# Merge transposes in the bank of the heads, and a wider spacing of norm, row transposes and router

## The diff under test

The merge transposes are written into bank 5 or 6, the bank whose heads have just been read, instead of bank 7. They no longer take a turn at the side bank and have two semaphores of their own: `merged_turned` (transposes done) and `merged_read` (read by VectorE). The next tile's head products into that bank wait for `merged_read` where they waited for `heads_read`. The norm of a tile's rows moves from slot 33 to 34, `normed` from 34 to 35, the second row transposes from 35 to 36, the router from 36 and 37 to 38 and 39, and the list grows by two slots. `next_norm_0` moves from 66 to 67. The function `group` returns its second argument, so `unit_at(k)` is `k % 16`, and the renamed items (`_a` and `_b` become `_0` and `_1`) stand where they stood; `sink_1` does nothing.

```diff
+def group(i, half):
+    return half
+def unit_at(k):
+    i, r = divmod(k, 16)
+    return 8 * group(i, r // 8) + r % 8
...
-AFTER += [(33, "norm"), (34, "normed"), (34, "turn_0"), (35, "turn_1"), (36, "router_0"), (37, "router_1")]
+AFTER += [(34, "norm"), (34, "turn_0"), (35, "normed"), (36, "turn_1"), (38, "router_0"), (39, "router_1")]
...
-NEXT = [(66, "next_norm_0"), (68, "next_turn_0"), (70, "next_mod_0"), (74, "next_lo_0"), (75, "next_norm_1"), (77, "next_turn_1"),
+NEXT = [(67, "next_norm_0"), (68, "next_turn_0"), (70, "next_mod_0"), (74, "next_lo_0"), (75, "next_norm_1"), (77, "next_turn_1"),
...
-SIDE_ITEMS = ("merged_0", "merged_1", "out_03", "out_13", "turn_0", "turn_1", "router_1")
+SIDE_ITEMS = ("out_03", "out_13", "turn_0", "turn_1", "router_1")
...
# ScalarE, merged_0 and merged_1
-                        act.wait_ge(side_free, len(SIDE) * it + SIDE[kind, i])
+                        act.wait_ge(merged_read, 8 * it + 2 * i + half + 1)
...
# VectorE, heads_0 and heads_1
-                            dve.wait_ge(side_full, len(SIDE) * it + SIDE["merged_0" if a else "merged_1", i - 1])
+                            dve.wait_ge(merged_turned, 8 * it + 2 * i - 1 + group(i - 1, g))
...
# VectorE, merged_0 and merged_1
-                        dve.wait_ge(side_full, len(SIDE) * it + SIDE[kind, i])
+                        dve.wait_ge(merged_turned, 8 * it + 2 * i + half + 1)
...
-                        dve.tensor_tensor(hT[0][:, 4 * half:4 * half + 4, :], bank[7][:, :].rearrange("p (a b) -> p a b", a=4),
-                                          bc(rows_t[:, R_GGRP + 4 * half:R_GGRP + 4 * half + 4], P), ALU.mult)\
-                            .then_inc(side_free, 1)
+                        dve.tensor_tensor(hT[0][:, at:at + 4, :], bank[5 + half][:, :].rearrange("p (a b) -> p a b", a=4),
+                                          bc(rows_t[:, R_GGRP + at:R_GGRP + at + 4], P), ALU.mult)\
+                            .then_inc(merged_read, 1)
...
# TensorE, products of probabilities and values
                             if m % 8 == 1 and m >= 16:
-                                pe.wait_ge(heads_read, 8 * it + m // 8 - 1)
+                                pe.wait_ge(merged_read, 8 * it + m // 8 - 1)
...
# TensorE, merged_0 and merged_1
-                        side_turn(i)
                         pe.wait_ge(merged, 8 * it + 2 * i + 1 + half)
                         for a in range(4):
-                            o = 512 * half + P * a
-                            ins = pe.transpose(bank[7][:, a * P:(a + 1) * P], og[:, o:o + P], ident)
-                        ins.then_inc(side_full, 1)
-                        side += 1
+                            o = 512 * group(i, half) + P * a
+                            ins = pe.transpose(bank[5 + half][:, a * P:(a + 1) * P], og[:, o:o + P], ident)
+                        ins.then_inc(merged_turned, 1)
```

More of the change, by code:

```diff
@@ L54, in keys @@
     return 0, TILES
-AFTER = [(8, "sink"), (11, "lift_a"), (12, "back_a"), (13, "heads_a"), (14, "scale_a"), (17, "merged_0"), (18, "split_0"),
-         (19, "lift_b"), (20, "back_b"), (21, "heads_b"), (22, "scale_b"), (24, "merged_1"), (25, "split_1")]
+AFTER = [(8, "sink_0"), (11, "lift_0"), (12, "back_0"), (13, "heads_0"), (14, "scale_0"), (16, "sink_1"), (17, "merged_0"), (18, "split_0"),
+         (19, "lift_1"), (20, "back_1"), (21, "heads_1"), (22, "scale_1"), (24, "merged_1"), (25, "split_1")]
 AFTER += [(25 + 4 * half + quarter, f"out_{half}{quarter}") for half in range(2) for quarter in range(4)]
-AFTER += [(33, "norm"), (34, "normed"), (34, "turn_0"), (35, "turn_1"), (36, "router_0"), (37, "router_1")]
+AFTER += [(34, "norm"), (34, "turn_0"), (35, "normed"), (36, "turn_1"), (38, "router_0"), (39, "router_1")]
 SLOTS = 16 * (TILES - 1) + AFTER[-1][0] + 1
-NEXT = [(66, "next_norm_0"), (68, "next_turn_0"), (70, "next_mod_0"), (74, "next_lo_0"), (75, "next_norm_1"), (77, "next_turn_1"),
+NEXT = [(67, "next_norm_0"), (68, "next_turn_0"), (70, "next_mod_0"), (74, "next_lo_0"), (75, "next_norm_1"), (77, "next_turn_1"),
         (81, "next_00"), (82, "next_01"), (83, "next_10"), (83, "next_mod_1"), (83, "next_hi_2"), (84, "next_hi_3"), (84, "next_lo_2"),
@@ L260, in trunk @@
         side_full, side_free = sem("side_full"), sem("side_free")
+        merged_turned, merged_read = sem("merged_turned"), sem("merged_read")
         out_hi, out_lo = sem("out_hi"), [sem("out_lo0"), sem("out_lo1")]
@@ L385, in attend @@
                 for kind, i, k in schedule(s):
-                    if kind in ("heads_a", "next_norm_0", "next_norm_1"):
+                    if kind in ("next_norm_0", "next_norm_1"):
                         powers(0, 1)
-                    if kind == "heads_b":
-                        powers(1, 2)
+                    if kind in ("heads_0", "heads_1"):
+                        powers(*((0, 1), (1, 2))[group(i, int(kind[-1]))])
                     if kind == "norm":
@@ L554, in attend @@
                         if k < UNITS:
-                            u = k % 16
+                            u = unit_at(k)
                             grp, st = unit(u)[0], u
@@ L565, in attend @@
                         if 0 <= m < UNITS and m % 2 == 0:
-                            n = keys(m // 16, m % 16)[1] * P
+                            n = keys(m // 16, unit_at(m))[1] * P
                             act.wait_ge(p_turned, UNITS * it + m + 1)
@@ L570, in attend @@
                             act.activation(pbuf[:, 3, 0:n], bank[3][:, 0:n], ACT.Copy).then_inc(pt_by_s, 1)
-                    if kind == "sink":
+                    if kind in ("sink_0", "sink_1") and group(i, int(kind[-1])) == 0:
                         act.wait_ge(sink_arg, TILES * it + i + 1)
@@ L575, in attend @@
                         spread_gate(6)
-                    if kind in ("lift_a", "lift_b"):
-                        half = "ab".index(kind[-1])
+                    if kind in ("lift_0", "lift_1"):
+                        half = int(kind[-1])
                         act.wait_ge(pv_done, UNITS // 2 * it + 8 * i + 4 * half + 4)
@@ L584, in attend @@
                         half = int(kind[-1])
-                        act.wait_ge(side_free, len(SIDE) * it + SIDE[kind, i])
+                        act.wait_ge(merged_read, 8 * it + 2 * i + half + 1)
                         if i:
                             act.wait_ge(side_full, len(SIDE) * it + SIDE["out_13", i - 1])
-                        part_h = slice(4 * half, 4 * half + 4)
+                        part_h = slice(4 * group(i, half), 4 * group(i, half) + 4)
                         act.activation(merged_hi[:, part_h, :], hT[0][:, part_h, :], ACT.Copy).then_inc(merged_hi_ready, 1)
@@ L879, in attend @@
                         dve.wait_ge(merged_hi_ready, 8 * it + 2 * i + half + 1)
-                        m = hT[0][:, 4 * half:4 * half + 4, :]
-                        dve.tensor_tensor(merged_lo[:, 4 * half:4 * half + 4, :], m, full(merged_hi[:, 4 * half:4 * half + 4, :]),
+                        part_h = slice(4 * group(i, half), 4 * group(i, half) + 4)
+                        dve.tensor_tensor(merged_lo[:, part_h, :], hT[0][:, part_h, :], full(merged_hi[:, part_h, :]),
                                           ALU.subtract)\
@@ L893, in attend @@
                         dve.tensor_copy(shift[:, :], bank[7][:, 0:EXPERTS]).then_inc(side_free, 1)
-                    if kind == "sink":
-                        dve.wait_ge(biased, UNITS * it + 16 * i + 8)
+                    if kind in ("sink_0", "sink_1") and group(i, int(kind[-1])) == 0:
+                        dve.wait_ge(biased, UNITS * it + 16 * i + 8 * int(kind[-1]) + 8)
                         dve.tensor_tensor(stat[:, 16:24], smin[:, i % 2, 0:8], sinks[:, :], ALU.add).then_inc(sink_arg, 1)
-                    if kind in ("heads_a", "heads_b"):
-                        a = kind == "heads_a"
-                        half = 0 if a else 1
+                    if kind in ("heads_0", "heads_1"):
+                        half = int(kind[-1])
+                        g = group(i, half)
@@ L901, in attend @@
                         dve.wait_ge(probs_ready, UNITS * it + 16 * i + 8 * half + 8)
-                        if a:
+                        if g == 0:
                             dve.wait_ge(sink_exp, TILES * it + i + 1)
                             chain.add(dve.tensor_tensor(ssum[:, i % 2, 0:8], ssum[:, i % 2, 0:8], stat[:, 16:24], ALU.add))
-                        chain.add(dve.reciprocal(rinv[:, 8 * half:8 * half + 8], ssum[:, i % 2, 8 * half:8 * half + 8]))
+                        chain.add(dve.reciprocal(rinv[:, 8 * g:8 * g + 8], ssum[:, i % 2, 8 * g:8 * g + 8]))
@@ L906, in attend @@
                         dve.wait_ge(back, 8 * it + 2 * i + half + 1)
-                        if a and i == 0:
+                        if i == 0 and half == 0:
                             dve.wait_ge(gate_turned, it + layer + 1)
```

(54 more changed lines are left out.)

## The program it belongs to

```python
hn = rmsnorm(x, g_mix) * (1 + sc1) + sh1
proj = jnp.dot(hn, w_in)
oa = window_sink_attention(rope(qa), rope(ka), va, sink)        # 8 heads, 128-wide window
ob = dense_block_attention(axial_rope(norm(qb)), axial_rope(norm(kb)), vb)   # 4 heads
oc = neighbourhood_attention(qc, kc, vc, rpb)                   # 4 heads, 8 x 16 window
merged = concatenate([rmsnorm(oa, g), rmsnorm(ob, g), rmsnorm(oc, g)])
x = x + gt1 * jnp.dot(merged, w_out)
hn = rmsnorm(x, g_ffn) * (1 + sc2) + sh2
aff = softmax(jnp.dot(hn, w_router))
gate, idx = lax.top_k(aff.T, cap)                               # per expert
x = x + gt2 * scatter_add(idx, gate * swiglu(take(hn, idx)))    # w_gate, w_up, w_down
```

## Where the time went without the edit

| what | value |
|---|---|
| median of three runs | 2576.0 us |
| profiled execution, own time | 2574.36 us |
| its span | 2572.6 us |
| TensorE matmuls busy | 2323.6 us (90%) |
| VectorE busy | 1769.0 us (69%) |
| ScalarE busy | 1492.3 us (58%) |
| chain that ended last, TensorE's share | 80% |
| chain that ended last, VectorE's share | 8% |

### Profiler output for the unedited kernel

One profiled execution on the slowest core, in us unless ns is written; L12 is line 12 of the kernel. 1 busy time (PEld: TensorE's weight loads), 2 busy tenths in 40 slices (PEclk: granted clock), 3 DMA queues, 4 the chain that ended last, 5 costly groups with the idle time before them and its releaser, 6 DMA issues.

```text
span 2572.6 us, 32676 instructions
## 1 busy us (share of the span) xinstructions
PE 2323.6 (90%) x11898; PEld 1702.1 (66%) x11898; DVE 1769.0 (69%) x2820; ACT 1492.3 (58%) x2653; POOL 503.5 (20%) x198
## 2 busy tenths in 40 slices
PE   5899889989589999999979989899984999999994
PEld 2556666656468888888736666565663888888883
DVE  1437645475479999999824575537546899999995
ACT  0326423354278888888613453325424888898884
POOL 0000000000013444433300000000000234443333
PEclk8899989999789999999979999899996999999997
DMA  9503112200469999999990300303005999999995
GB/s 402 231 1 132 50 56 88 110 38 18 164 263 384 384 397 383 394 384 387 373 414 28 131 26 34 135 1 132 17 34 226 363 385 390 390 393 387 381 379 194
DMA packets 54287, 583.91 MB, mean 227 GB/s; under 512 B 6095, under 2 KB 6095, under 8 KB 22865
## 3 DMA queue, kind: packets, MB, share of 16 engines
q1 hardware_dynamic: 36288, 514.87, 48.8%
q0 software_dynamic: 14384, 54.36, 7.1%
q10 hardware_dynamic: 3456, 12.58, 1.3%
HBM read 544.04 MB, written 39.85 MB: 227 GB/s over the span
## 4 chain that ended last, share of the span: by engine, by line
PE 80%; DVE 8%; DMA 7%; issue 3%; ACT 2%; POOL 1%; ACTq 0%; SPq 0%; POOLq 0%; DVEq 0%
PE bank L1406 9%; PE bank L1407 9%; PE bank L1408 9%; PE bank L1188 8%; PE bank L1419 5%; PE bank L1421 5%; PE bank L1420 5%; DMA ring<-in_w_ada 4%; PE bank L1263 3%; PE bank L1280 3%; PE bank L1293 3%; PE bank L1325 3%; PE bank L1326 2%; PE bank L1327 2%; PE bank L1184 2%
## 5 line engine op out<-in xcount | busy, mean ns | idle before, releaser
L1021 DVE TENSOR_TENSOR ring_r<-ring,w_hi 128x1024 fp32r<-128x1024 f32 x768 | 885.5, 1218 | 9.4 <-ACT w_hi L622 9.4
L622 ACT ACTIVATE w_hi<-ring 128x1024 fp32r<-128x1024 f32 x768 | 738.0, 1047 | 0.0
L1408 PE MATMUL bank<-w_hi,x_lo 128*128 128x512 f32 x1024 | 403.5, 394 | 0.0
L367 POOL TENSOR_TENSOR stat<-stat,neg_half 128x1 f32<-128x1 f32 (+2 forms) x88 | 67.6, 768 | 1037.6 <-DVE stat L924 509.9
L562 ACT ACTIVATE pbuf<-pbuf,smin 128x256 f32<-128x256 f32 (+2 forms) x192 | 117.5, 612 | 260.6 <-DVE smin L844 256.6
L420 POOL DMA_INDIRECT residual<-nat,idx_t x16 | 156.3, 9770 | 401.6 <-DVE nat L1052 401.6
L1188 PE MATMUL bank<-ring,hT 128*128 128x512 f32 x512 | 226.7, 599 | 0.0
L1408 PEld LDWEIGHTS bank<-w_hi,x_lo 128*128 128x128 f32 x1024 | 193.2, 189 | 45.1
L1406 PE MATMUL bank<-w_hi,merged_hi 128*128 128x512 f32 x512 | 204.4, 399 | 12.4 <-DVE x_lo L1030 12.4
L1419 PE MATMUL bank<-w_hi,hid_hi 128*128 128x512 f32 x512 | 207.9, 406 | 0.0
L420 POOL DMA_INDIRECT residual<-xn,idx_t x16 | 139.2, 8701 | 330.3 <-DVE xn L1052 290.1
(11 more groups left out here) (204 smaller groups left out, 4015.0 us busy)
## 6 DMA issues: line engine op xcount, KB each, us to landing
ring<-in_w_gate SPq DMA_DIRECT2D x64, 2048.0 KB, 10.2
ring<-in_w_up SPq DMA_DIRECT2D x64, 2048.0 KB, 9.8
ring<-in_w_down SPq DMA_DIRECT2D x64, 2048.0 KB, 9.8
ring<-in_w_ada SPq DMA_DIRECT2D x24, 2048.0 KB, 23.6
ring<-in_w_in SPq DMA_DIRECT2D x16, 2048.0 KB, 24.4
ring<-in_w_out SPq DMA_DIRECT2D x8, 2048.0 KB, 10.1
residual<-X POOLq DMA_DIRECT2D x16, 512.0 KB, 3.0
normed<-xn POOLq DMA_DIRECT2D x16, 512.0 KB, 3.1
```

Of the source, the lines that this page charges most:

```text
L622: act.activation(w_hi[at % HI][:, :, :], ring[j][:, kk:kk + 2, :], ACT.Copy).then_inc(hi_ready, 1)
L1021: dve.tensor_tensor(ring_r[j][:, kk:kk + 2, :], ring[j][:, kk:kk + 2, :], full(w_hi[at % HI][:, :, :]), ALU.subtract).then_inc(lo_ready, 1)
L1408: ins = pe.matmul(out, lo, high, start=False, stop=(k == KT - 1))
```

## Timing with the edit

New time over old: 0.9829, so faster.

The kernel with the change took 2532.28 us (median of four runs, 2527.98 to 2533.51) against 2575.89 us for the kernel before: 43.6 us less, a ratio of 0.9829 with a 95% interval of 0.9812 to 0.9846. The forecast was 2555 us, 21 us less, with a range down to 2543.

What follows compares the result with a forecast made beforehand. The prediction took TensorE, working its slots in order, to set the pace in attention. Savings of 10 + 8 + 3 = 21 us gave a forecast of 2555 us, range 2543 to 2569.

Steps and rivals of the forecast that it cites:

- TensorE sets the pace, and the side bank's waits stretch it: In attention TensorE works its slots in order; waits at the side bank around this change idle it 21.2 us.
- half comes back, 10 us, in the steady tiles: Waits ahead of merge transposes, row transposes and router: 10 of 21.2 us saved, some idle time reappearing at the next scores.
- the first term: Second merge transpose of a sequence's last tile: 8 of 14.2 us saved, with the router result behind heads and scaling.
- The term for slow matmuls: After the last tile's gap matmuls took 0.63 us, later 0.39; a shorter gap saves an estimated 3 us over four sequences.
- All of it passes through to the end: All 21 us lie ahead of the last output product, whose end releases the next weight loads, so they reach the end.
- The danger: Next tile's head products stall about 1 us in each of 24 half tiles, ending near 2579 us; chance of slower 0.07.

Runs made afterwards that it cites:

- the wider spacing alone: Kernel before with the changed kernel's slot lists (norm, row transposes, router later), merge transposes still in the side bank: 2545.51 us against 2576.62.

## Looking back

### Why the prediction was wrong: the right direction, half the size

The main cause of the 43.6 us is two sets of waits in TensorE's ordered work, of nearly equal size. One is at the side bank, which merge transposes, output products, row transposes and router use by turns: with the merge transposes in the heads' bank and nothing else changed, the kernel took 2555.8 us, 20.8 less than the kernel before. The other is the router standing ahead of the next tile's last eight heads: with the router alone two slots later it took 2557.8 us, 19.5 less. Both together took 2539.0 us, 38.3 less, so they add up nearly in full. The remaining moves of norm and row transposes bring some 5 us more, on the edge of what the runs resolve. With the router alone put back in the whole change, 34 us of the 43.6 were lost. The two sets give their time back in different ways. With the router moved, TensorE's idle time fell by 19.6 us and the profiled span by 17.6. With the bank alone, the idle time fell by 5.5 us only, as 11.3 of the 16.2 us that went came up at other waits; the other 13.8 us lie in time shown as busy, some 6 us of them by the granted clock, an estimate (TensorE was shown busy at the lower level, 0.50, for 128.7 us before and 116.7 us then). In the whole change that time is 140.1 us, so over the run the clock gave nothing there.

- **TensorE sets the pace, and the side bank's waits stretch it.** Right. When the merge transposes kept their new bank but TensorE was made to wait as before, the time was 2547.9 us, the same within 2.4 us as with the wider spacing alone (2545.5). So what the bank adds to the spacing lies in the waits and not in the bank itself.

- **Of the 21.2 us that TensorE idles ahead of merge transposes (4.2), row transposes (12.9) and router (4.1), half comes back, 10 us, in the steady tiles; the rest turns up elsewhere.** This step failed; the steps between the first three tiles of the four sequences gave 24.0 us. Three things were wrong in it. Less than half turned up elsewhere: of the 21.2 us, 5.9 are left (4.1 at the row transposes and 1.8 at the router), and over all of TensorE's waits around the change 49.2 us went and 16.5 came up at others. Then the list was short: the first output product waited at the same side bank for VectorE's read of the merged half, 9.0 us over the run, a row transpose for the same read, 3.0 us, and both fell to nothing; and the scores' wait for probabilities, 25.6 us, fell to 16.4, since VectorE no longer had the router's result ahead of the heads. The forecast saw that order in VectorE's queue only in the last tile, though the same items stand in the same order in every tile. Last, the steps fell by more than their idle time: from tile 0 to 1 of the first sequence TensorE's idle time ahead of its instructions fell by 1.76 us (3.44 to 1.68, summed over the timeline), the step by 2.81 us (42.52 to 39.71), at a granted clock of 1.00 in both. With the bank alone changed, this step's idle time stayed at 3.5 us, and the step still fell by 0.74 us. The Trainium skill's page "Perfetto Trace Analysis", section "Tensor Engine Instruction (MATMUL, LD_WEIGHTS)", says that the profiler estimates a matmul's end from its size and a delay of SBUF. The trace agrees in so far as 1.05 of the 2.81 us lay in time shown as busy, while the work was the same.

- **The last tiles give 8 us of the 14.2 us that their second merge transposes wait for scaled heads, and 3 us of slow matmuls after that gap.** Right in kind, but the first term was too small: the last tiles gave 18.2 us, of which TensorE's idle time is 14.4 us (32.6 to 18.2 us over the four stretches from the third tile's first output product to the last tile's last one). The wait for scaled heads fell from 14.2 to 1.5 us, as VectorE does the heads while TensorE does the router. Before, the heads' reciprocals started at 358.24 us, 0.15 us after the router's result that stood ahead of them. The same section of the Trainium skill's "Perfetto Trace Analysis" says that VectorE, ScalarE and GpSimd run strictly in order; this row agrees. The last steps of the second sequences fell by 6.3 and 4.7 us, those of the first by only 2.4 and 2.5 us: there TensorE runs earlier into the row transposes of the next sequence, whose rows aren't normed yet, and idles 2.58 us. In the first layer's second sequence the granted clock was 0.89 over the 39 us to the last tile's output before, and 1.00 over the 32 us after. The term for slow matmuls came out near its size all the same: over the four stretches TensorE was shown busy at the lower clock level for 34.4 us before and 30.2 us after, and at that level matmuls started 0.43 us apart instead of 0.23, so this is worth some 2 us, an estimate.

- **All of it passes through to the end.** Right: in the profiled executions 41.1 us were saved at the end of the last sequence's last output product, and the span is 41.5 us shorter.

- **The danger: the next tile's head products stall for VectorE's read of the merged halves, and that eats the gain.** It didn't come about. No row shows the head products waiting for that read. Their wait for VectorE's copy of the probabilities did grow, from 11.4 to 17.4 us, and 5.4 us in which no releaser shows came up beside it.

With the router alone put back in the whole change, the 34 us lost are more than the 24 us that the whole spacing adds to the bank (2555.8 to 2532.3). The profiled spans of these two kernels, the whole change with and without the router put back, differ by 37.3 us. Of that 27.5 us are idle time of TensorE: the last tiles' wait for scaled heads is 12.3 us longer, the router's for the copy of the row transposes just ahead of it 13.2 us (1.8 to 15.0), the scores' for probabilities 6.5 us, and some others are shorter. The other 9.8 us are time shown as busy, with two steps in which the granted clock fell to 0.50, at 3.2 us each.

Two things stay open: why the clock fell in those two steps and not in the first sequences, where TensorE had the same gaps; and what shortens the time shown as busy in a steady tile with the bank alone, at a clock of 1.00 and with the same work.

### What to carry to other kernels

An item that takes little time can cost much by where it stands in an ordered queue: look at what stands behind it, in every tile and not only where the gap is longest. Where engines share a bank by turns, list all waits that end at that bank, the readers' too, before pricing a move. Rows of idle time alone don't price it: they told the gain of the router's move (19.6 us less idle, 17.6 us less span) and a quarter of the bank's (5.5 us of 19.3), so look at the time shown as busy and at the granted clock of the same stretch as well. Spacing helps only with other work in the gap: the row transposes moved later helped with the router moved too, and were slower than no spacing at all without it (2566.2 against 2555.8 us).

### What the runs showed of the hardware that was not expected

The granted clock fell after a stretch with gaps in one sequence, and not after the same gaps in another. In the whole change with the router put back, TensorE was busy 5.27 us of the 8 us from 606 to 614 us at a clock of 0.99, and in the next 8 us, busy throughout, it was granted 0.50, which is the lower of its two levels (1.2 GHz). At the same place of the first sequence, 310 to 318 us, it was busy 5.26 us of 8, and the clock was 1.00 then and in the next 8 us. The same stretch of the kernel before, 582 to 622 us, was at 1.00. So the gaps alone don't tell, and no run here shows what does. The step from tile 1 to 2 took 43.4 us in each second sequence, against 40.2 in the first ones: 3.2 us each that no row of idle time shows, as TensorE's idle time in that step was even shorter, 2.73 us against 4.12.
